# A mixer step: convolution out of PSUM with a projected halo, cell scaled by ScalarE, second half reordered

### Which function is being tuned?

```python
h = rmsnorm(x, norm_pre_mix[l])
proj = h @ w_in[l]
aq, ak, av, mq, mk, mv, mo, mi, mf, gates = jnp.split(proj, split_points, axis=-1)
...
mqk = jax.nn.silu(causal_depthwise_conv(jnp.concatenate([mq, mk], axis=-1), conv_w[l], conv_b[l]))
mq, mk = jnp.split(mqk, 2, axis=-1)
cell = mlstm_chunkwise(...)
cell = head_rmsnorm(cell, mlstm_head_norm[l].reshape(M_HEADS, M_V_DIM)).astype(x.dtype)
mlstm_out = jax.nn.sigmoid(mo) * cell.reshape(B, S, M_V_W)
...
merged = g_attn * (attn_out @ w_attn_branch[l]) + g_mlstm * (mlstm_out @ w_mlstm_branch[l])
x = x + rmsnorm(merged @ w_out[l], norm_post_mix[l])
...
y = (jax.nn.silu(gate) * up) @ w_ffn_out[l]
```

### What does the change do?

- hT, the transposed input, gets 8 more columns ahead of its 256. ScalarE copies the last 3 tokens of the tile before into them, and a convolution block projects 259 columns instead of 256. conv_buf and its halo copies are gone.
- ScalarE computes the first tap with the bias from PSUM into cacc; VectorE adds the other three, reading PSUM. The bank is free after the last of them.
- ScalarE scales the cell out of PSUM (cell_norm into cellg); VectorE then makes the product with the output gate out of SBUF in one operation, which also takes in the addition of one that POOL did (one_plus).
- In a step's second half, TensorE's order goes from ST1, OUT0, PN1, KV, MT0, OUT1, CV, MT1, Q, MV and QT, MO to ST1, KV, OUT0, PN1, MV, MT0, OUT1, CV2 and CV3, Q, MT1, CV0 and CV1, MO, QT0; QT1 goes into the next step. The other engines' orders follow.
- The step before the core's own half computes two convolution blocks instead of four.

The diff, without the renamed semaphores and shifted indices:

```diff
         def groups(t):
-            return [2, 3, 0, 1] if p_main(t) or p_edge(t) else [2, 3]
+            return [2, 3, 0, 1] if p_main(t) else [2, 3]
...
-                     ("ST1a", S), ("ST1b", S), ("OUT0a", M), ("OUT0b", M), ("PN1a", S), ("PN1b", S), ("KV0", P), ("KV1", P), ("OUT1a", M), ("OUT1b", M)]
-            order += [("CV%d" % m, P) for m in groups(t)]
-            order += [("Q0", PM), ("Q1", PM), ("MV0", P), ("MV1", P), ("MO0", PM), ("MO1", PM)]
+                     ("ST1a", S), ("ST1b", S), ("KV0", P), ("KV1", P), ("OUT0a", M), ("OUT0b", M), ("PN1a", S), ("PN1b", S), ("MV0", P), ("MV1", P),
+                     ("OUT1a", M), ("OUT1b", M), ("CV2", P), ("CV3", P), ("Q0", PM), ("Q1", PM), ("CV0", PM), ("CV1", PM), ("MO0", PM), ("MO1", PM)]
             return [k for k, there in order if there]
 
         def pt_order(t):
             S, G, P, PM = has_s(t), has_g(t), has_p(t), p_main(t)
-            order = [("KT", G), ("TP0", S), ("TP1", S), ("TP2", S), ("TP3", S), ("A0", P), ("A1", P), ("AO0", S), ("AO1", S),
-                     ("MT0", S), ("MT1", S), ("QT0", PM), ("QT1", PM or p_edge(t))]
-            return [k for k, there in order if there]
+            before = p_main(t - 1) or p_edge(t - 1)
+            order = [("QT1", t - 1, before), ("KT", t, G), ("TP0", t, S), ("TP1", t, S), ("TP2", t, S), ("TP3", t, S), ("A0", t, P), ("A1", t, P),
+                     ("AO0", t, S), ("AO1", t, S), ("MT0", t, S), ("MT1", t, S), ("QT0", t, PM)]
+            return [(k, step) for k, step, there in order if there]
...
-            hT = [sb("hT%d" % i, [128, 8, T1], BF16) for i in range(2)]
...
-            conv_buf = sb("conv_buf", [128, 4, T1 + 3], F32)
+            cellg = [sb("cellg%d" % c, [128, 512], BF16) for c in range(CPT)]
...
-                    emptied("PN%da" % c, t)
-                    emptied("PN%db" % c, t)
+                    e.wait_ge(mo_done, CPT * (t - NT1) + c + 1)
...
-                    group(R[:, 0:T1], [(Wi[:, k, C_MQ + m * 128:C_MQ + (m + 1) * 128], h[:, k, :]) for k in range(8)]).then_inc(fl, 1)
+                    group(R[:, 0:T1 + 3], [(Wi[:, k, C_MQ + m * 128:C_MQ + (m + 1) * 128], h[:, k, HO - 3:HO + T1]) for k in range(8)]).then_inc(fl, 1)
...
                     if M:
                         y_block(t, 0)
                         x_block(t, 1)
+                    if p_main(t - 1) or p_edge(t - 1):
+                        q_transposes(t - 1, 1)
...
-                    if M:
-                        out_block(t, 0)
-                    if S:
-                        pn_block(t, 1)
                     if P:
                         kv_block(t, 0)
                         kv_block(t, 1)
+                    if M:
+                        out_block(t, 0)
+                    if S:
+                        pn_block(t, 1)
+                    if P:
+                        tok_block("MV", t, 0, C_MV)
+                        tok_block("MV", t, 1, C_MV)
                     if S:
                         mo_transposes(t, 0)
                     if M:
                         out_block(t, 1)
                     if P:
-                        for m in groups(t):
-                            cv_block(t, m)
-                    if S:
-                        mo_transposes(t, 1)
+                        cv_block(t, 2)
+                        cv_block(t, 3)
                     if PM:
                         tok_block("Q", t, 0, C_AQ)
                         tok_block("Q", t, 1, C_AQ)
-                    if P:
-                        tok_block("MV", t, 0, C_MV)
+                    if S:
+                        mo_transposes(t, 1)
                     if PM:
-                        q_transposes(t, 0)
-                    if P:
-                        tok_block("MV", t, 1, C_MV)
-                    if PM or p_edge(t):
-                        q_transposes(t, 1)
-                    if PM:
+                        cv_block(t, 0)
+                        cv_block(t, 1)
                         tok_block("MO", t, 0, C_MO)
                         tok_block("MO", t, 1, C_MO)
+                        q_transposes(t, 0)
...
-                    copy3(hT[(t + 1) % 2][:, :, c * 128:(c + 1) * 128], T[:, 0:1024]).then_inc(fr, 1)
+                    if c == 0 and t >= 0:
+
+                        b, n = pt_at("A1", t - 1)
+                        e.wait_ge(tfree1[b], n + 1)
+                        e.activation(out=hT[(t + 1) % 2][:, :, HO - 3:HO], in_=hT[t % 2][:, :, HO + T1 - 3:HO + T1], func=AF.Copy)
+                    copy3(hT[(t + 1) % 2][:, :, HO + c * 128:HO + (c + 1) * 128], T[:, 0:1024]).then_inc(fr, 1)
...
+                def cell_norm(t, c):
+                    e.wait_ge(cscale, CPT * (t - NT1) + c + 1)
+                    for half in range(2):
+                        b, n = ring_at("PN%d%s" % (c, "ab"[half]), t)
+                        for par in range(2):
+                            h = 2 * half + par
+                            ins = e.activation(out=cellg[c][:, h * 128:(h + 1) * 128], in_=RB[b][:, par * 256:par * 256 + 128], func=AF.Copy,
+                                               scale=cst_s[:, c, 8 + h:9 + h])
+                        ins.then_inc(rfree1[b], 1)
...
-                def evict_conv(t, m):
+                def conv_first(t, m):
+
                     R, fr = src_of("CV%d" % m, t)
-                    if seen.n.get(("cv", m), 0):
-
-                        e.wait_ge(cb_halo, halo_count(t, m))
-                    seen.n[("cv", m)] = 1
-                    e.activation(out=conv_buf[:, m, 3:3 + T1], in_=R[:, 0:T1], func=AF.Copy).then_inc(fr, 1)
+                    if t >= 0 and (m >= 2 or t >= NT1):
+
+                        e.wait_ge(mqk_done, mqk_count(t, [2, 3, 0, 1].index(m) + 1))
+                    e.activation(out=cacc[:, m, :], in_=R[:, 0:T1], func=AF.Identity, scale=convw[:, m, 0:1], bias=convb[:, m:m + 1]).then_inc(cb_first, 1)
 
                 def conv_tanh(t, m):
-                    e.wait_ge(cb_conv, mqk_count(t + 1, groups(t).index(m) + 1))
+                    b, n = ring_at("CV%d" % m, t)
+                    e.wait_ge(rfree1[b], n + 1)
                     e.activation(out=ctanh[:, m, :], in_=cacc[:, m, :], func=AF.Tanh).then_inc(tanh_c, 1)
...
-                        e.wait_ge(rfree1[b], n + 1)
+                        e.wait_ge(mo_done, CPT * (t - NT1) + c + 1)
                     e.activation(out=tmo[:, c, :], in_=R[:, :], func=AF.Tanh, scale=0.5).then_inc(fr, 1)
...
                     if M:
                         x_tanh(t, 1)
+                    if p_main(t - 1) or p_edge(t - 1):
+                        evict_q(t - 1, 1)
...
-                    if M:
-                        out_squares(t, 0)
-                    if S:
-                        cell_squares(t, 1)
+                    if S:
+                        cell_norm(t, 0)
                     if P:
                         evict_v(t, 0)
                         evict_v(t, 1)
+                    if M:
+                        out_squares(t, 0)
+                    if P:
                         log_f(t)
                     if S:
+                        cell_squares(t, 1)
+                    if P:
+                        evict_mv(t, 0)
+                        evict_mv(t, 1)
+                    if S:
                         evict_o("MT", mlstm_oT, t, 0)
+                    if M:
+                        out_squares(t, 1)
+                    if S:
+                        cell_norm(t, 1)
                     if P:
-                        evict_conv(t, 2)
-                        evict_conv(t, 3)
-                    if M:
-                        out_squares(t, 1)
-                    if P and len(groups(t)) == 4:
-                        evict_conv(t, 0)
-                        evict_conv(t, 1)
+                        conv_first(t, 2)
+                        conv_first(t, 3)
+                        conv_tanh(t, 2)
+                    if PM:
+                        conv_first(t, 0)
+                        conv_first(t, 1)
+                    if P:
+                        conv_tanh(t, 3)
                     if S:
                         evict_o("MT", mlstm_oT, t, 1)
-                    if P:
-                        conv_tanh(t, 2)
-                        evict_mv(t, 0)
-                    if PM:
-                        evict_q(t, 0)
-                    if P:
-                        evict_mv(t, 1)
-                        conv_tanh(t, 3)
-                    if PM or p_edge(t):
-                        evict_q(t, 1)
                     if PM:
                         mo_tanh(t, 0)
                         mo_tanh(t, 1)
                     if t + 2 < N:
                         square_x(t + 2, 0)
                         square_x(t + 2, 1)
-
-
-            def halo_count(t, m):
-                n = t + 1
-                if n <= NT1 - 1:
-                    return 2 * (n - 1) + (m - 2) + 1
```

(144 more changed lines are left out.)

8 lines of the change are left out of this document (1 added, 7 removed).

### Where does the old version spend its time?

How to read it: one execution, slowest core, us unless ns; L and a number is a source line. 1 busy time by engine, 2 the same in 40 slices (tenths; PEclk the granted TensorE clock), 3 DMA queues, 4 the chain that set the end, 5 groups by cost and what they waited for, 6 DMA issues and landing times. The chain is left out here.

```text
span 2568.5 us, 45851 instructions; the slowest of 8 cores (2556.1 to 2568.5 us)
## 1 busy us (share of the span) xinstructions
PE 2109.8 (82%) x14034; PEld 1256.4 (49%) x14201; DVE 1115.3 (43%) x2885; ACT 955.0 (37%) x2133; POOL 730.0 (28%) x1170
## 2 busy tenths in 40 slices
PE   3555567888878778888887884979999999999998
PEld 2444444655655556555555553434444444444443
DVE  4555446566665665666555551212121212222211
ACT  2444445555554445445444532212121212222111
POOL 1222222334443434434344343311112020201102
PEclk8666677999999999999999997979999999999999
DMA  6444111011111101111111005982011120202001
GB/s 180 148 147 148 52 52 35 22 48 52 52 51 35 52 26 52 43 52 51 51 35 43 18 34 134 163 129 83 34 66 49 51 89 11 90 19 89 33 33 50
DMA packets 77533, 167.13 MB, mean 65 GB/s; under 512 B 8048, under 2 KB 36336, under 8 KB 77168
## 3 DMA queue, kind: packets, MB, share of 16 engines
q1 hardware_dynamic: 51424, 146.88, 17.2%
q0 software_dynamic: 25872, 17.30, 5.3%
HBM read 147.91 MB, written 33.55 MB: 71 GB/s over the span
## 5 line engine op out<-in xcount | busy, mean ns | idle before, releaser
L1609 PE MATMUL RG<-h2T,Wfi 128*128 128x512 bf16 x2755 | 612.1, 380 | 4.9 <-ACT h2T L1669 1.8
L1609 PEld LDWEIGHTS RG<-h2T,Wfi 128*128 128x128 bf16 x2816 | 274.9, 98 | 329.0 <-issue 5.2
L377 PE MATMUL RB<-hT,Wi 128*128 128x256 bf16 x2832 | 364.1, 287 | 38.9 <-DVE mo_out L1236 38.9
L377 PEld LDWEIGHTS RB<-hT,Wi 128*128 128x128 bf16 x2832 | 284.8, 103 | 93.3 <-issue 45.7
L377 PE MATMUL RB<-Wi,hT 128*128 128x512 bf16 (+2 forms) x1752 | 281.2, 307 | 57.6 <-DVE rr L1303 35.7
L1652 PE MATMUL RG<-Wfo,actT 128*128 128x512 bf16 x1380 | 310.4, 383 | 18.6 <-DMA Wfo<-w_fo 17.2
L1723 DVE TENSOR_TENSOR actT<-sg,RG 128x512 bf16<-128x512 bf16 x176 | 121.0, 688 | 451.2 <-PE RG L1609 421.6
L1686 ACT ACTIVATE sg<-RG 128x512 bf16<-128x512 f32 x176 | 104.6, 596 | 372.6 <-PE RG L1609 372.6
L1652 PEld LDWEIGHTS RG<-Wfo,actT 128*128 128x128 bf16 x1408 | 138.5, 98 | 189.2 <-issue 26.5
L377 PEld LDWEIGHTS RB<-Wi,hT 128*128 128x128 bf16 x1800 | 144.8, 100 | 175.3 <-issue 68.6
L1282 DVE SCALAR_TENSOR_TENSOR cacc<-conv_buf,convw_s,cacc 128x256 f32<-128x256 f32 x288 | 179.7, 624 | 31.8 <-DVE cacc L1282 0.9
(11 more groups left out here) (171 smaller groups left out, 3051.7 us busy)
## 6 DMA issues: line engine op xcount, KB each, us to landing
out<-xr SPq DMA_DIRECT2D x64, 512.0 KB, 2.8
x_sb<-xp SPq DMA_DIRECT2D x32, 512.0 KB, 4.9
x_sb<-xm SPq DMA_DIRECT2D x32, 512.0 KB, 3.5
xr<-xm SPq DMA_DIRECT2D x32, 512.0 KB, 4.3
xh<-out SPq DMA_DIRECT2D x32, 512.0 KB, 4.9
xr<-out SPq DMA_DIRECT2D x32, 512.0 KB, 3.3
Wfi<-w_fi POOLq DMA_DIRECT2D x22, 512.0 KB, 23.6
xr<-w_in SPq DMA_DIRECT2D x18, 512.0 KB, 8.7
```

Source lines behind the costliest of these rows:

```text
L377: ins = e.matmul(out_ap, lhsT=l, rhs=r, start=(i == 0), stop=(i == n - 1))
L1609: ins = e.matmul(RING[u % NR], lhsT=l, rhs=r, start=(i == 0), stop=(i == n - 1))
```

### How long did it take before?

| | |
|---|---|
| time, median of 3 runs | 2571.01 us (lowest 2568.53) |
| the profiled execution: its own time | 2570.06 us |
| its span on the slowest core | 2568.5 us |
| TensorE busy | 2109.8 us, 82% |
| VectorE busy | 1115.3 us, 43% |
| ScalarE busy | 955.0 us, 37% |
| GpSimd busy | 730.0 us, 28% |
| TensorE busy from 300 to 400 us | 63.30 us |
| TensorE busy from 1000 to 1100 us | 80.89 us |
| TensorE busy from 1700 to 1800 us | 89.46 us |

### Did it help?

Change in run time: +3.9%.

The change makes the kernel slower: the ratio to the kernel before is 1.0386, with a 95% interval of 1.0264 to 1.0507. The two that are left took 2656.17 and 2682.39 us, the kernel before 2571.01 us.

A forecast was written before the change was run, and what follows sets the result against it. The prediction took TensorE, held up by the other engines, as the limit: 9 us a step removed less 6.9 us of new waits gains 32 us over 15 steps, less 14 us lost in the first half, 18 us: 2553 us, range 2505 to 2598.

The forecast's parts named there:

- TensorE's three waits for the rotated queries, the output scaling and the cell's banks: Mixer steps, nearly all in the second half: 50.3, 46.4 and 38.9 us of TensorE waiting, 9.0 us a step, would go.
- new waits of 6.9 us: Second half of a step: four new waits of 0.9, 1.4, 3 and 1.6 us would give back most of the gain.
- The wait for ScalarE's scaling of the cell: Second half of the step's own values: would wait for ScalarE to scale the cell behind two evictions, 0.9 us.
- that of the attention scores for a query: First scores: would wait for a query eviction queued behind two squares of 1.05 us, 1.6 us.
- The first convolution block waits: First convolution block: needs a bank that ScalarE frees only after the output's squares, 1.4 us.
- a gain of 2.1 us a step: Mixer steps: what 9 us removed less 6.9 us of new waits leaves, 32 us over 15 steps.
- The 3 us for the cell transposes: Second cell transposes: would stand behind two convolutions, a query rotation and a gating product on VectorE, 3 us.
- the steps ahead of the own half would lose 1.1 us each: First half of the steps: convolutions last on TensorE, chain with a 1.28 us table load; 1.1 us in some 13 steps.
- one of VectorE's convolution products would take 0.41 us out of PSUM: VectorE's convolution: the other three products, read from PSUM, should cost near 0.41 us, where three took 1.66 us.
- The way to a slower time that was given: Cell transposes and scores wait 3 us longer a step than counted: about 2600 us; slower by over 2% given 0.11.

### Why was the prediction wrong?

The kernel was forecast at 2553 us and took 2656. The main cause: in the core's own half the second cell output, one operation of VectorE, was queued behind an output scaling, two convolutions, a query rotation and a gating product, although its inputs were ready 9 us earlier (cell scaled at 1090.28 us, product started at 1099.17 us). TensorE's transposes of it then came 16.7 us, in the mean of the own steps, after the second output block had started, against 10.3 us before the change. With that operation alone put back ahead of the output scaling the kernel took 2586 to 2591 us, 66 us less than the changed kernel's 2656. The second cause: in the 16 steps ahead of the own half the convolution stood last; with the old order there alone the kernel took 2612 us, 44 us less. With both mended, and two more operations moved that had held back the bank of the first convolution block, it took 2499.5 us, 2.9% below the kernel before, with every operation of the change in place. Against the forecast the own half is off by 66 us (32 us less forecast, 34 more measured) and the steps ahead by 27 (14 more forecast, 41 measured).

The table sets the stretch, from the start of the second output block to that of the second cell transposes, beside the rest of a step. Each figure is the mean of 13 own steps of core 7, in us.

| kernel | stretch | rest of the step | step |
|---|---|---|---|
| before the change | 10.3 | 62.4 | 72.7 |
| changed | 16.7 | 58.4 | 75.1 |
| changed, throwaway matmuls in the waits | 16.7 | 58.5 | 75.2 |
| changed, the bank of the first convolution block freed earlier | 14.4 | 59.3 | 73.7 |
| changed, cell output put back | 12.4 | 59.1 | 71.4 |
| changed, both of these moves | 8.7 | 58.8 | 67.5 |

The change shortened the rest of a step by 4 us, and its order lengthened the stretch by 6. Among the kernels that start from the changed one the rest stays within 1 us, and the step follows the stretch.

- That TensorE's three waits for the rotated queries, the output scaling and the cell's banks would go, 9.0 us a step: right. None of them is left in the trace after.
- That new waits of 6.9 us would take most of it back: right in kind, too small in size. The wait for ScalarE's scaling of the cell grew by 0.8 us a step (forecast 0.9), that of the attention scores for a query is 1.7 us (1.6). The first convolution block waits 2.1 us for its bank (forecast 1.4), and the second cell transposes wait 4.3 us for the cell output (forecast 3). That alone makes a sum of about 0 where a gain of 2.1 us a step was forecast; measured was a loss of 2.1 us a step, besides 5.6 us in the first full step.
- The step that failed is the adding up: each wait of TensorE was taken as a term, and the work between the waits as given. It isn't given. The granted clock between 460 and 1400 us fell from 0.97 to 0.92, and the four convolution blocks of a step, 32 matmuls in 3.65 us before, took 3.34 and 3.14 us for two pairs; on core 0 TensorE's busy time in 14 own steps rose from 855.0 to 882.5 us, 2.0 us a step. But a better clock in these blocks wins nothing back: with throwaway matmuls in the waits both pairs took 1.95 us and a step still 75.2 us. What counts is the stretch. While VectorE and GpSimd need longer for it than TensorE does, TensorE's time inside it, waiting or working, fast or slow, is free. With the cell output put back they no longer do, and then the bank wait and the slower blocks behind it do cost: the stretch is 12.4 us with them and 8.7 without. A wait says where to look; the length of the stretch that ends in it says what it costs. With the bank wait alone taken away, 33.0 us in all, some 20 us came back in the next wait, and the time still fell by 25 us, because the stretch had become 2.3 us shorter.
- The 3 us for the cell transposes, the wait that came out furthest above its term, counted two convolutions, a query rotation and a gating product. They left out what stood ahead of these: the second output scaling itself (1.41 us), and GpSimd's output addition (2.48 us), which comes before the norm that this scaling waits for. The cell output's own length wasn't named either: the second one took 1.75 us in 15 of 16 own steps, where GpSimd added a query at the same time, and the first 0.68 us.
- That the steps ahead of the own half would lose 1.1 us each, 14 us together: right in kind, at a third of the size. They lost 2.9 us each, 43 us over 15 of them. TensorE's gate rows (small matmuls on the cell's gates, next in its order) wait 68.1 us over 15 steps against 32.9 us before, 2.3 us more a step. The forecast named the table load in the chain but gave no working for its 1.1 us; measured, nothing projects behind the convolution's taps any more, and the whole chain lies open.
- That one of VectorE's convolution products would take 0.41 us out of PSUM: 0.48 us in the mean, against 0.62 us out of SBUF before. VectorE's saving is real, 113 us of busy time, but it was no limit.

The range of 2505 to 2598 us was missed because the large errors all point the same way: the two waits inside the stretch, the work between the waits and the steps ahead all came out longer than counted. The way to a slower time that was given, about 2600 us, named the cell transposes rightly and the scores wrongly.

### What carries over to other kernels?

When work moves to another engine, place its consumer by when its last input is ready, not by where the code reads well: an in-order engine that holds a ready, short operation behind long ones delays every engine that waits for it. To price a new order, don't add up the waits of the busiest engine; follow the longest chain over all engines from one of its blocks to the block that waits, and compare that length before and after. And filling a wait with throwaway work is a cheap test of whether the engine's own speed there matters at all, as long as the rest of the step is read too.

### What did the runs show of the hardware?

TensorE's clock fell toward its lower level, 1.2 GHz, in the blocks right behind the two longer waits of the changed kernel: 16 matmuls of 259 columns took 3.34 us, at a granted clock of 0.55, after 2.31 us of idling, and 3.14 us, at 0.58 together with the transposes ahead of them, after 4.11 us. It stayed at 2.4 GHz (1.00) when throwaway transposes stood in the waits, and the same blocks took 1.95 us. A wait of that length alone doesn't bring it about: before the change 32 matmuls of 256 columns took 3.65 us at 1.00 after 2.70 us of idling. Over 460 to 1400 us of the changed kernel, and then of the run with the throwaway transposes, the rows are, with TensorE's busy time, the granted clock, the DMA share and GB/s:

```profile
460.00:1400.00 940.00, 785.57 (x6386) 0.92 0.13 43
```

```profile
460.00:1400.00 940.00, 836.42 (x7669) 0.95 0.15 43
```

A clock won back this way gave no time. And it was lower elsewhere in the step: from the first scores to the first output block the granted clock was 0.96 in the changed kernel, 0.95 with the throwaway transposes and 0.93 where both waits had been removed (means of 13 steps of core 7). What ties the two isn't shown.

A VectorE product of two operands in SBUF (128x512, bf16) took 0.68 us while GpSimd was idle and 1.75 us when it started 0.10 us after a GpSimd addition of 1.31 us. The Trainium skill, "SBUF — State Buffer", section "Who interferes with whom", says that a VectorE instruction with two SBUF inputs contends with a GpSimd instruction that reads SBUF for a pair of ports that is locked to one of them at a time, and that the order of issue decides which one blocks. The trace agrees: GpSimd started first and ended at 1100.38 us, and the product ended at 1100.92, about 0.5 us later.

A ScalarE operation of 128x256 out of PSUM took 384 ns in the mean as a copy before the change and 568 ns after it with the tap and the bias as columns of a tile. The Trainium skill, "ScalarE: Activation LUTs", section "What ACT_TABLE_LOAD costs", gives about 93 ns for each such operand; the trace's 184 ns for two agree.
